# Expert items of at most 224 rows instead of 256 in a hybrid decoder block

## The diff under test

The cap of an item becomes 224 rows (`CAP`), the widest body 224 columns, and the lists are cut in pieces of 224 slots, each piece a column of 128 and one of 96. There can be up to 18 extra items instead of 15 and four rounds of flags instead of three. The slot's place is worked out with a multiplication and a shift (division by 224) and a few dependent steps in place of a mask and a shift by 7; the table of extra items decodes its column in two more steps. The row numbers read back (`x_idx`) move into the upper part of another buffer, and the lists in DRAM are cleared by two transfers. The buffers of the items stay at 256 columns (`ITEM`).

```diff
 ITEM = 256
-LISTS = SEQ // P
-MAX_EXTRA = 15
+CAP = 224
+MAX_EXTRA = 18
 ITEMS = N_EXP + MAX_EXTRA
 GROUP = 8
-ROUNDS = SEQ // ITEM - 1
-WIDTHS = [132, 148, 168, 184, ITEM]
+ROUNDS = (SEQ - 1) // CAP
+LISTS = 2 * (ROUNDS + 1)
+CAP_BITS = 21
+CAP_MUL = (1 << CAP_BITS) // CAP + 1
+WIDTHS = [132, 148, 168, 184, CAP]
...
-        eq = kn(unit10[0:1, 512:512 + MAX_EXTRA * n_flags], MAX_EXTRA)
-        order = kn(unit[1][0:1, 2048:2048 + MAX_EXTRA * n_flags], MAX_EXTRA)
+        eq = kn(pairB[0:1, 4096:4096 + MAX_EXTRA * n_flags], MAX_EXTRA)
+        order = kn(unit[1][0:1, 1024:1024 + MAX_EXTRA * n_flags], MAX_EXTRA)
...
-        x_idx = sb("x_idx", [P, N_EXP * LISTS], I32)
+        no_rows = sb("no_rows", [P, 160], I32)
+        x_idx = unit[3][:, 3136:3136 + N_EXP * LISTS].bitcast(I32)
...
-            pool.dma_start(list_dram.rearrange("(p c) o -> p (c o)", p=P), x_idx[:, :]).then_inc(list_clear, 16)
+            step.do(pool.memset(no_rows[:, :], NO_ROW))
+            for half in range(2):
+                pool.dma_start(list_dram.rearrange("(p c) o -> p (c o)", p=P)[:, 160 * half:160 * half + 160],
+                               no_rows[:, :]).then_inc(list_clear, 16)
...
-                            one_pass([ITEM])
+                            one_pass([CAP])
...
-                step.do(dve.tensor_copy(slot_i[:, t, :], slot[:, t, :]))
-                dve.tensor_scalar(slot_lo[:, t, :], slot_i[:, t, :], P - 1, 8, ALU.bitwise_and, ALU.logical_shift_left)
-                step.do(dve.tensor_scalar(slot_hi[:, t, :], slot_i[:, t, :], 7, None, ALU.logical_shift_right))
-                step.do(dve.tensor_tensor(slot[:, t, :], slot_hi[:, t, :], slot_lo[:, t, :], ALU.add))
+                step.do(dve.tensor_scalar(slot_i[:, t, :], slot[:, t, :], float(CAP_MUL), None, ALU.mult))
+                step.do(dve.tensor_scalar(slot_hi[:, t, :], slot_i[:, t, :], CAP_BITS, None, ALU.logical_shift_right))
+                step.do(dve.scalar_tensor_tensor(out=slot[:, t, :], in0=slot_hi[:, t, :], scalar=float(-CAP), in1=slot[:, t, :],
+                                                 op0=ALU.mult, op1=ALU.add))
+                row_part = small[:, 24:28]
+                step.do(dve.tensor_scalar(row_part, slot[:, t, :], float(P), float(1 - P * N_EXP * LISTS), ALU.is_ge, ALU.mult))
+                step.do(dve.scalar_tensor_tensor(out=slot[:, t, :], in0=slot[:, t, :], scalar=float(N_EXP * LISTS),
+                                                 in1=row_part, op0=ALU.mult, op1=ALU.add))
+                step.do(dve.scalar_tensor_tensor(out=slot[:, t, :], in0=slot_hi[:, t, :], scalar=2.0, in1=slot[:, t, :],
+                                                 op0=ALU.mult, op1=ALU.add))
...
-                dve.tensor_scalar(flag[:, N_EXP * r:N_EXP * (r + 1)], counts[0:1, :], float(ITEM * (r + 1)), None,
+                dve.tensor_scalar(flag[:, N_EXP * r:N_EXP * (r + 1)], counts[0:1, :], float(CAP * (r + 1)), None,
...
-            dve.tensor_scalar(item_e[0:1, extra], item_col[0:1, extra], 3, None, ALU.logical_shift_right)
+            step.do(dve.tensor_scalar(item_e[0:1, extra], item_col[0:1, extra], 3, None, ALU.logical_shift_right))
+            step.do(dve.tensor_scalar(item_col[0:1, extra], item_col[0:1, extra], 7, 1, ALU.bitwise_and,
+                                      ALU.logical_shift_left))
+            step.do(dve.scalar_tensor_tensor(out=item_col[0:1, extra], in0=item_e[0:1, extra], scalar=float(LISTS),
+                                             in1=item_col[0:1, extra], op0=ALU.mult, op1=ALU.add))
```

More of the change, by code:

```diff
@@ L222, in build @@
         slot = sb("slot", [P, NT, TOP_K])
-        slot_i, slot_lo, slot_hi = (sb(n, [P, NT, TOP_K], I32) for n in ("slot_i", "slot_lo", "slot_hi"))
+        slot_i, slot_hi = (sb(n, [P, NT, TOP_K], I32) for n in ("slot_i", "slot_hi"))
         where = sb("where", [P, NT, TOP_K], I32)
         row_id = sb("row_id", [P, NT, TOP_K], I32)
-        x_idx = sb("x_idx", [P, N_EXP * LISTS], I32)
+        no_rows = sb("no_rows", [P, 160], I32)
+        x_idx = unit[3][:, 3136:3136 + N_EXP * LISTS].bitcast(I32)
         g_next, g_now = sb("g_next", [P, 2, 1]), sb("g_now", [P, 2, 1])
@@ L478, in _ @@
                       channel_multiplier=1).then_inc(row_ids, 1)
-            step.do(pool.memset(x_idx[:, :], NO_ROW))
-            pool.dma_start(list_dram.rearrange("(p c) o -> p (c o)", p=P), x_idx[:, :]).then_inc(list_clear, 16)
+            step.do(pool.memset(no_rows[:, :], NO_ROW))
+            for half in range(2):
+                pool.dma_start(list_dram.rearrange("(p c) o -> p (c o)", p=P)[:, 160 * half:160 * half + 160],
+                               no_rows[:, :]).then_inc(list_clear, 16)
             step.do(pool.memset(above, 0.0))
@@ L503, in to_lists @@
                         in_=row_id[:, t, c:c + 1], in_offset=None).then_inc(list_out, 16)
-            pool.wait_ge(list_clear, 16)
+            pool.wait_ge(list_clear, 32)
             for u in range(6, N_UNITS + 1):
@@ L529, in _ @@
             pool.wait_ge(da_turned, NT)
-            pool.iota(val_c, pattern=[[2, ROUNDS], [LISTS, N_EXP]], base=2, channel_multiplier=0,
+            pool.iota(val_c, pattern=[[1, ROUNDS], [8, N_EXP]], base=1, channel_multiplier=0,
                       allow_small_or_imprecise_dtypes=True).then_inc(item_iotas, 1)
@@ L1721, in _ @@
             for r in range(R):
-                dve.tensor_scalar(flag[:, N_EXP * r:N_EXP * (r + 1)], counts[0:1, :], float(ITEM * (r + 1)), None,
+                dve.tensor_scalar(flag[:, N_EXP * r:N_EXP * (r + 1)], counts[0:1, :], float(CAP * (r + 1)), None,
                                   ALU.is_gt)
                 ins = dve.tensor_scalar(packed[:, N_EXP * r:N_EXP * (r + 1)], counts[0:1, :],
-                                        float(-ITEM * (r + 1)), 256.0, ALU.add, ALU.mult)
+                                        float(-CAP * (r + 1)), 256.0, ALU.add, ALU.mult)
             step.do(ins)
```

## The program it belongs to

```python
logits = (xt @ router_w + router_b).astype(jnp.float32)
top_val, top_idx = lax.top_k(logits, TOP_K)          # TOP_K = 4 of 32 experts
gates = jax.nn.softmax(top_val, axis=-1)
...
def expert_block(args):
    rows, e = args
    xb = xt[rows]
    gu = xb @ w_gu[e] + b_gu[e]                      # 1024 -> 2048
    glu = jnp.minimum(gu[:, :D_FF], SWIGLU_LIMIT)
    lin = jnp.clip(gu[:, D_FF:], -SWIGLU_LIMIT, SWIGLU_LIMIT)
    act = glu * jax.nn.sigmoid(SWIGLU_ALPHA * glu) * (lin + 1)
    return act @ w_down[e] + b_down[e]               # 1024 -> 1024
...
y = jax.ops.segment_sum(ys * row_gate[:, None], row_tok, num_segments=T)
```

## Where the time went without the edit

| what | value |
|---|---|
| time, median of 3 runs | 2373.15 us (2372.42 to 2374.28) |
| profiled execution, its own time | 2369.1 us |
| its span | 2367.3 us |
| mean granted TensorE clock | 0.99 of full speed |
| busy PE / PEld / DVE / ACT / POOL | 97% / 84% / 33% / 26% / 11% of the span |
| L1043, matmuls of the items | 1576.1 us busy, 12288 records, mean 291 ns |
| chain that ended last | PE 95%, of it L1043 66% |

### Its profile

One profiled execution on the slowest core, in us unless ns is written; L12 is line 12 of the kernel. 1 busy time (PEld: TensorE's weight loads), 2 busy tenths in 40 slices (PEclk: granted clock), 3 DMA queues, 4 the chain that ended last, 5 costly groups with the idle time before them and its releaser, 6 DMA issues.

```text
span 2367.3 us, 41329 instructions
## 1 busy us (share of the span) xinstructions
PE 2304.7 (97%) x15445; PEld 1984.7 (84%) x15447; DVE 774.3 (33%) x1839; ACT 606.5 (26%) x1276; POOL 257.1 (11%) x235
## 2 busy tenths in 40 slices
PE   7999999999989999999999999999999999999995
PEld 4444554566579999999999999989999999999995
DVE  3342222677652223222222223312222232222225
ACT  2123121344312222222222222212222222222222
POOL 1000000021230001001100001000000000001002
PEclk9999999999999999999999999999999999999998
DMA  8000001210168899989999799966977788798787
GB/s 295 35 1 0 0 16 56 90 61 28 64 217 256 273 293 297 283 279 295 283 286 292 217 283 298 306 194 194 293 237 219 229 275 246 237 286 281 220 252 257
DMA packets 441065, 486.66 MB, mean 206 GB/s; under 512 B 24536, under 2 KB 417928, under 8 KB 440988
## 3 DMA queue, kind: packets, MB, share of 16 engines
q1 hardware_dynamic: 420140, 450.33, 57.7%
q0 software_dynamic: 20656, 35.56, 7.1%
q10 hardware_dynamic: 224, 0.16, 0.0%
HBM read 475.54 MB, written 49.58 MB: 222 GB/s over the span
## 4 chain that ended last, share of the span: by engine, by line
PE 95%; issue 1%; DVE 1%; ACT 1%; DMA 1%; POOL 0%; SPq 0%; DVEq 0%; POOLq 0%
PE PS L1043 66%; PE PS L649 14%; PE PS L845 5%; PE PS L978 2%; PE PS L936 2%; PE PS L818 1%; PE PS L785 1%; PE PS L807 1%; PE PS L730 0%; PE PS L727 0%; PE PS L864 0%; DVE unit L1521 0%; PE PS L685 0%; PE PS L622 0%; PE PS L959 0%
## 5 line engine op out<-in xcount | busy, mean ns | idle before, releaser
L1043 PE MATMUL PS<-pairA,unit 128*128 x12288 | 1576.1, 291 | 5.1 <-issue 4.1
L1043 PEld LDWEIGHTS PS<-pairA,unit 128*128 128x128 f32 x12288 | 1553.4, 190 | 21.3 <-issue 10.0
L649 PE MATMUL PS<-pairA,unit 128*128 128x512 f32 (+1 forms) x528 | 233.1, 597 | 2.3 <-issue 2.3
L1296 ACT ACTIVATE unit<-PS,cur_b 128x256 f32<-128x256 f32 x256 | 107.5, 471 | 454.7 <-PE PS L1043 454.7
L1784 DVE TENSOR_SCALAR unit<-PS,cur_b 128x256 f32<-128x256 f32 x256 | 112.0, 479 | 337.0 <-PE PS L1043 336.8
L545 POOL DMA_INDIRECT unit<-h_dram,cur_x x66 | 68.6, 1040 | 1279.7 <-DVE cur_x L1780 1197.2
L649 PEld LDWEIGHTS PS<-pairA,unit 128*128 128x128 f32 (+1 forms) x528 | 97.9, 189 | 119.9 <-issue 119.3
L1283 ACT ACTIVATE unit<-unit 128x512 f32<-128x512 f32 x128 | 80.7, 631 | 445.4 <-DVE unit L1784 445.4
L1287 ACT ACTIVATE unit<-PS,cur_b 128x256 f32<-128x256 f32 x256 | 107.5, 471 | 316.2 <-PE PS L1043 316.2
L1791 DVE TENSOR_SCALAR unit<-unit 128x512 f32<-128x512 f32 x128 | 54.7, 427 | 339.6 <-ACT unit L1287 339.4
L1773 DVE COPY cur_b<-b_all 128x24 f32 x32 | 6.7, 208 | 437.6 <-ACT unit L1296 433.7
(11 more groups left out here) (253 smaller groups left out, 1261.9 us busy)
## 6 DMA issues: line engine op xcount, KB each, us to landing
unit<-in_expert_w_gu_dram SPq DMA_DIRECT2D x256, 1024.0 KB, 5.2
unit<-in_expert_w_down_dram SPq DMA_DIRECT2D x128, 1024.0 KB, 6.6
unit<-in_w_in_dram SPq DMA_DIRECT2D x6, 2048.0 KB, 15.3
pairB<-in_x_dram SPq DMA_DIRECT2D x16, 512.0 KB, 6.6
unit<-in_w_out_dram SPq DMA_DIRECT2D x2, 2048.0 KB, 9.3
h_dram<-pairA SPq DMA_DIRECT2D x8, 512.0 KB, 2.6
acc_dram<-pairB SPq DMA_DIRECT2D x8, 512.0 KB, 3.5
pairB<-acc_dram SPq DMA_DIRECT2D x8, 512.0 KB, 6.4
```

The source lines that it names most:

```text
L649: ins = pe.matmul(ps, lhs, rhs, start=(k == 0), stop=(k == KD - 1))
L1043: ins = pe.matmul(bank(s)[:, ITEM * j:ITEM * j + w], slot_w[s][:, k, P * j:P * j + P], xa_cols[:, ITEM * k:ITEM * k + KD * ITEM + w][:, ba ...
L1296: ins = act.activation(yT[:, 2 * s + j, :], bank(s)[:, ITEM * j:ITEM * j + ITEM], ACT.Identity, bias=cur_b[:, 2 * NF + 2 * s + j:2 * NF + ...
```

## A guess before measuring

The prediction took TensorE to carry the chain of waits from 674 us, the expert items' matmuls holding 66% of it. A 10.4 us gain less 1.0 us cost gave -9.4 us: 2363.8 us, range 2361.0 to 2367.5.

## Timing with the edit

Change in run time: -0.3%.

| what | before | after |
|---|---|---|
| time, median (lowest to highest), 7 runs each | 2371.56 us (2368.37 to 2374.28) | 2365.36 us (2361.07 to 2366.17) |
| ratio after to before, 95% interval | | 0.997 (0.996 to 0.9981) |
| same pair again, second series: 15 and 5 runs | 2373.54 us | 2361.45 us, ratio 0.9954 (0.9941 to 0.9968) |
| span of the profiled execution | 2367.3 us | 2363.5 us |
| PE busy | 2304.7 us | 2297.2 us |

The change is faster by 0.2 to 0.6%. Lines of the changed file stand 4 to 16 further down: L1043 becomes L1049 and L1784 becomes L1800, for example.

A forecast was written before the change was run, and what follows sets the result against it.

The forecast's parts named there:

- Whether the rows fit: Wide item's gather, 0.92 MB at 4,224 bytes a row: about 218 rows, so no expert exceeds 224 and no extra item appears.
- a loss of 66: If the wide expert exceeds 224 rows: extra item, about 76 us less 10.4 saved, about 2439 us; slower by over 0.2%: 0.04.
- The gain: Wide item's three TensorE passes, 256 to 224 columns: 3.45 us a pass, 10.4 us in all, on the path.
- The cost of the slot arithmetic: About three more dependent VectorE steps a tile, about 0.2 us each: 0.5 us on the path from tile 6, ahead of first item.
- The other 0.5 us: Slot steps of the six earlier tiles, in the attention stage: most hides, 0.5 us allowed.
- The longer table of extra items: List grows from 1440 to 2304 elements: three operations from 1.65 to about 2.6 us, hidden beside the first item's passes.
- The sum: Whole kernel: -10.4 + 1.0 = -9.4 us, giving 2363.8 us; faster by over 0.2% given 0.92.

## Looking back

### Why the prediction held, and the term that it missed

The main cause of the outcome: one item of 32, that of an expert with about 218 rows, ran three passes of 24.2 us at 224 columns instead of 27.63 us at 256, on the engine that carries the path. That is 10.24 us in the chain of waits; with the widest body narrowed alone, in the kernel before, the time fell by 10.05 us (2363.49 against 2373.54; between 7.1 and 13.8 us less). A loop on SyncE that the change makes longer gives 1.5 us of it back.

- **Whether the rows fit.** The prediction worked out from the bytes of the wide item's gather (0.92 MB at 4,224 bytes a row) that it holds about 218 rows and no extra item appears. So it was: 32 items after the change, 0.92 MB in the same gather. This decided between a gain of 9 us and a loss of 66.
- **The gain.** Forecast 3.45 us a pass by proportion to the width, measured 3.41; forecast 10.4 us, measured 10.24. It kept its size to the end, since TensorE gets no new wait behind the wide item: from there to the second to last pass the chain is 658.70 us long with the wide body at 256 and at 224 columns.
- **The cost of the slot arithmetic: wrong.** The prediction put 0.5 us of the longer VectorE steps on the path ahead of the first item and 0.5 us into the attention stage. The steps did get longer (1.20 us for 0.68), but the choice that they delay is ready at 664.92 us, and TensorE works through the early gathered rows until 666.61 us. With everything but the width changed, the items began 17.08 us after the last logits; in the kernel before, 17.16. The other 0.5 us didn't appear either: in an execution of the changed kernel (its loop on SyncE cut short, which acts only at the end) that kept its clock through the attention stage as the profile before did, the first item began at 674.74 us, against 674.63. The cost was nil within 0.1 us, where 1.0 was forecast.
- **The longer table of extra items.** Forecast 2.6 us an operation and hidden; measured 2.55 us and hidden: in that same execution the wide item, half-way through the items, began at 1550.25 us, 0.36 us later than before.
- **The cost that was not foreseen.** The prediction counted the larger number of possible extra items (`MAX_EXTRA`, 18 for 15) only as a longer table. It is also the number of turns of a loop on SyncE, which stands between its last load of weights and the reading of the sums for the final norm. Each turn that finds no item costs 0.50 us, and three more delay the reading from 9.06 to 10.56 us after the second to last pass. With the loop cut from 18 turns to 3 in the changed kernel that wait was 3.11 us and the time 2356.03 us, where the changed kernel took 2361.45. Those 15 turns, as many as the kernel before has, were worth 7.45 us of that wait, nearly what the whole change gains.
- **The sum.** -10.24 + 1.5 = -8.7 us, where -9.4 was forecast: that the sum came so near is in part luck, as the wrong cost of 1.0 us stood in for another one of 1.5. The first series of 7 runs each showed 6.2 us between the medians and the second, of 15 and 5, 12.1: executions of one and the same kernel spread by up to 7 us, most of the longer ones at a lower mean clock. Among executions at a mean clock of 0.990, the kernel before took 2369.1 to 2370.3 us (four) and the changed one 2361.1 to 2363.9 (six, median 2361.2): 8.6 us between the medians of these few.

Each turn of SyncE's loop shows two gaps of 0.12 to 0.13 us, one behind the line of the condition and one behind that of the loop, and the whole turn is 0.50 us. The Trainium skill says, in "Advanced Engine Details and Errata", section "Control Flow Timing", that a compare-and-branch takes about 108 ns. The gaps are near that; that they are these branches is not shown, and the other half of the turn is time on SyncE's other instructions.

### What to carry to other kernels

A dimension that only bounds something ("up to so many items") can still be run: search the program for every loop over it, on the engines that issue transfers too, and look at what stands behind each loop at the end of the kernel. When a body is chosen by a count from the data, read the count from the trace, by the bytes of the gather that feeds it, before pricing the bodies; it says which side of a cap the data falls on. A narrower pass on the engine that bounds pays in full only when nothing behind it takes over, which the distance between two later points of the chain shows directly.

### What the runs showed of the hardware

A turn of a loop whose condition fails costs SyncE 0.50 us (7.45 us for 15 turns), with no transfer issued in it.

TensorE's granted clock fell in four of the six profiles at the same places of code that the change leaves alone, and not in the other two: to 0.72 to 0.77 of full speed from 20 to 30 us, a mean of its two levels, 1.2 and 2.4 GHz, and to 0.81 to 0.91 from 152 to 170 us, where TensorE was busy for all 18 us in the executions that fell and in those that didn't. The chain shows an idle time of 2.55 us ahead of the first of these stretches in the changed kernel, 2.77 us in the execution with the cut loop, which kept its clock, and 1.94 us with the width alone, which lost it; what decides it stays open. It is worth 2.95 us by 412 us in the first profile of the changed kernel, a third of what this change moves.
